# First layer's attention: values stationary with transposed outputs, and probabilities scaled before the transposes

## The edit

The first layer gets its own attention function on each engine. The probabilities are multiplied by the reciprocal of their sum before the transposes (head 0 by DVE, head 1 by ACT). Two units share one product with the values: the values (64 columns) are stationary, the transposed probabilities of the two units (256 columns) move, and head 0 fills PSUM partitions 0 to 63, head 1 partitions 64 to 127. The result is the transposed output, so the transposes and copies ahead of the output projection go; the rows of the output weights are loaded in the order that the transposed output has. On DVE, the work that waits for the exponentials of unit a-1 now stands ahead of the bound of unit a. Beside this, weight tiles that were loaded by two transfers are loaded by one, and the down weights of two experts of the third layer by one instead of two.

```diff
         def k_pieces(src, k, n):
             v = src.rearrange("(k p) n -> p k n", p=P)
-            return [((lambda slot, a=a: ring[:, slot, 0:k * n].rearrange("p (k n) -> p k n", k=k)[:, a:a + k // 2, :]),
-                     v[:, a:a + k // 2, :]) for a in (0, k // 2)]
+            return [((lambda slot: ring[:, slot, 0:k * n].rearrange("p (k n) -> p k n", k=k)), v)]
...
         for j in range(2):
-            proj_tile(k_pieces(d["w_out_ab"][0][:, 512 * j:512 * (j + 1)], 8, 512), 1 if j else 7)
+            rows_of = d["w_out_ab"][0].rearrange("(g c p n) m -> c n g p m", g=2, c=2, p=4)
+            proj_tile([((lambda slot, c=c, g=g: ring[64 * c:64 * c + 64, slot, :].rearrange("q (g p m) -> q g p m", g=2, p=4)[:, g]),
+                        rows_of[c, :, g, :, 512 * j:512 * (j + 1)]) for c in range(2) for g in range(2)], 1 if j else 7)
...
                 else:
-                    parts = [(dst[:, 2048 * q:2048 * q + 2048],
-                              self.w[2][bass.ds(e * 2 + q, 1)].rearrange("o (p j) n -> p (o j n)", p=P))
-                             for q in range(2)]
+                    parts = [(dst.rearrange("p (q n) -> p q n", q=2),
+                              self.w[2][bass.ds(e * 2, 2)].rearrange("q (p j) n -> p q (j n)", p=P))]
...
+        PT2 = [x.rearrange("p (i c n) -> p i c n", i=2, c=2) for x in (WK[:, 2048:4096], V[:, 1024:3072])]
+        OT_AB = HT[:, :].rearrange("p (c n) -> p c n", n=1024)
...
# PE
+            def attend_ab():
+                units = attention[0]
+                n = len(units)
+                def scores(a):
+                    u = units[a]
+                    if a >= 2:
+                        pe.wait_ge(sem("exp_done"), a - 1)
+                    for c in range(2):
+                        ins = pe.matmul(PS[:, 2 * (a % 2) + c, 0:u.nk], lhsT=u.q[c], rhs=u.k[c], start=True, stop=True)
+                    ins.then_inc(sem("s_done"), 1)
+                def probs_T(a):
+                    u = units[a]
+                    pe.wait_ge(sem("pn_dve"), a + 1)
+                    pe.wait_ge(sem("pn_act"), a + 1)
+                    if a:
+                        pe.wait_ge(sem("pt_dve"), a)
+                        pe.wait_ge(sem("pt_act"), a)
+                    for c in range(2):
+                        for j in range(u.nk // P):
+                            ins = pe.transpose(PS[:, 4 + c, j * P:(j + 1) * P], PR[:, a % 2, c, j * P:(j + 1) * P], ident[:, :])
+                    ins.then_inc(sem("pT_done"), 1)
+                def values(q):
+                    u = units[2 * q]
+                    pe.wait_ge(sem("pt_dve"), 2 * q + 2)
+                    pe.wait_ge(sem("pt_act"), 2 * q + 2)
+                    if q:
+                        pe.wait_ge(sem("o_out"), 2 * q)
+                    for j in range(u.nk // P):
+                        for c in range(2):
+                            ins = pe.matmul(PS[64 * c:64 * c + 64, 6, 0:256], lhsT=u.v[c][:, j, :],
+                                            rhs=PT2[q % 2][:, :, c, j * P:(j + 1) * P], start=(j == 0), stop=(j == u.nk // P - 1))
+                    ins.then_inc(sem("pv_done"), 2)
+                for a in range(n + 2):
+                    if a < n:
+                        scores(a)
+                    if 1 <= a <= n:
+                        probs_T(a - 1)
+                    if a - 1 in MOD_IN[0]:
+                        mod_cols(MOD_IN[0][a - 1])
+                    if a >= 3 and a % 2:
+                        values((a - 3) // 2)
+                    if a in MOD_IN[0]:
+                        mod_tile(MOD_IN[0][a])
...
# project_out on PE
-                for t in range(C):
+                for t in range(C if l else 0):
...
-                pe.wait_ge(sem("ot"), OT_AT[l] + C)
+                if l:
+                    pe.wait_ge(sem("ot"), OT_AT[l] + C)
...
# ACT
+            def attend_ab():
+                units = attention[0]
+                n = len(units)
+                for a in range(n + 2):
+                    if a >= 2:
+                        b = a - 2
+                        act.wait_ge(sem("pT_done"), w.next("pT_done"))
+                        if b >= 4:
+                            act.wait_ge(sem("pv_done"), 2 * (b // 2) - 2)
+                        copy(PT2[b // 2 % 2][:, b % 2, 1, 0:units[b].nk], PS[:, 5, 0:units[b].nk]).then_inc(sem("pt_act"), 1)
+                    if 1 <= a <= n:
+                        b = a - 1
+                        act.wait_ge(sem("ri_ready"), b + 1)
+                        act.activation(PR[:, b % 2, 1, 0:units[b].nk], PR[:, b % 2, 1, 0:units[b].nk], ACT.Copy,
+                                       scale=ri[:, b % 2, 1:2]).then_inc(sem("pn_act"), 1)
+                    if a < n:
...
                             # exponentials of unit a, as before
+                    if a in MOD_IN[0]:
+                        mod_raw(MOD_IN[0][a])
...
-            out_T(0, (0, 1, 2, 3))
...
# DVE; bound(u, p) is the function of before
+            def attend_ab():
+                units = attention[0]
+                n = len(units)
+                for a in range(n + 3):
+                    if 2 <= a <= n + 1:
+                        b = a - 2
+                        dve.wait_ge(sem("pT_done"), b + 1)
+                        if b >= 4:
+                            dve.wait_ge(sem("pv_done"), 2 * (b // 2) - 2)
+                        dve.tensor_copy(PT2[b // 2 % 2][:, b % 2, 0, 0:units[b].nk], PS[:, 4, 0:units[b].nk]).then_inc(sem("pt_dve"), 1)
+                    if 1 <= a <= n:
+                        u, p = units[a - 1], (a - 1) % 2
+                        dve.wait_ge(sem("exp_done"), w.next("exp_done"))
+                        if u.sinks is not None:
+                            dve.tensor_tensor(sm[:, p, :], sm[:, p, :], es[:, p, :], ALU.add).then_inc(sem("dve_step"), 1)
+                            dve.wait_ge(sem("dve_step"), w.next("dve_step"))
+                        if a >= 3:
+                            dve.wait_ge(sem("pn_act"), a - 2)
+                        dve.reciprocal(ri[:, p, :], sm[:, p, :]).then_inc(sem("ri_ready"), 1)
+                        dve.wait_ge(sem("ri_ready"), a)
+                        dve.tensor_scalar(PR[:, p, 0, 0:u.nk], PR[:, p, 0, 0:u.nk], ri[:, p, 0:1], None, ALU.mult).then_inc(sem("pn_dve"), 1)
+                    if a < n:
+                        bound(units[a], a % 2)
+                    if a >= 4 and a % 2 == 0:
+                        q = (a - 4) // 2
+                        u = units[2 * q]
+                        dve.wait_ge(sem("pv_done"), w.next("pv_done", 2))
+                        g, h = q // 8, q % 2
+                        dve.tensor_copy(OT_AB[:, u.t, 512 * g + 256 * h:512 * g + 256 * h + 256], PS[:, 6, 0:256]).then_inc(sem("o_out"), 2)
+                dve.wait_ge(sem("o_out"), n)
```

More of the change, by code:

```diff
@@ L245, in moe_tiles @@
             order = [c for c in range(n) if c not in (n - 4, n - 3, n - 1)[0:HELD[m]]]
-            tiles.extend((None, ("used", 96 * m + c + 1)) for c in order)
+            pair = lambda c: m == 2 and (c < 2 or (c < n - 1 and (c - 2) % 3 < 2))
+            tiles.extend(([None] * (2 if pair(c) else 1), ("used", 96 * m + c + 1)) for c in order)
         moe_tiles(0, 96)
@@ L260, in build @@
         wkv = d["w_kv_b_2"][0]
-        proj_tile([((lambda slot, a=a: ring[:, slot, a:a + 512]), wkv[:, a:a + 512]) for a in (0, 512)], 1)
+        proj_tile([((lambda slot: ring[:, slot, 0:1024]), wkv[:, :])], 1)
         mod_tiles(28, 36)
@@ L265, in build @@
         moe_tiles(2, 48)
-        def transfers(n):
-            return 1 if any(a <= n < a + 96 - h for a, h in zip(moe_at[0:2], HELD)) else 2
         def landed_at(n):
-            return 16 * sum(transfers(m) for m in range(n % RING, n + 1, RING))
+            return 16 * sum(len(tiles[m][0]) for m in range(n % RING, n + 1, RING))
         class Moe:
@@ L450, in build @@
         CS = V[:, 3200:3968].rearrange("p (c t) -> p c t", c=3)
-        OT = [QT[:, 0:KC * n * P].rearrange("p (c k t) -> p k c t", c=n, k=KC) for n in (4, 2)]
+        OT = [HT[:, :].rearrange("p (c k t) -> p k c t", c=4, k=KC), QT[:, 0:2048].rearrange("p (c k t) -> p k c t", c=2, k=KC)]
         OT.append(X[:, 2:4, :].rearrange("p a n -> p (a n)").rearrange("p (k c t) -> p k c t", k=KC, t=P))
@@ L497, in mod_part @@
             return (KT if n < 16 else QT)[:, at:at + 512]
-        MODC = PS[:, 6, P:P + 240]
+        MODC = PS[:, 6, 256:496]
         MOD_IN = [{2 + 2 * i: 4 + i for i in range(12)}, {2 + i: 16 + i for i in range(12)}, {1 + i: 28 + i for i in range(8)}]
@@ L518, in build @@
         OR_AT = [0, 8, 12]
-        OT_AT = [0, 4, 6]
+        OT_AT = [None, 0, 2]
         PT_DVE = [0, None, len(attention[0])]
@@ L1023, in expert_out @@
                     x = c - 2 if tail else c
-                    pe.wait_ge(sem(f"landed{mo.slot(x)}"), li * (32 if mo.small else 16) + mo.landed(x))
```

(33 more changed lines are left out.)

## What the kernel has to compute

```python
# kind A (mask and sink) and kind B (neither); q: 64 wide, k and v shared by 4 heads each
s = (q @ k.T) * 0.125 + mask            # tokens of x see 512 keys, tokens of ctx see 256
p = softmax(s)                          # kind A: the sink's logit is one more term of the sum
o = p @ v                               # 64 wide per head
mixed = concat(heads of A, heads of B) @ w_out_ab
x = x + gate * mixed
```

## Baseline

| what | value |
|---|---|
| device time, median of 3 runs | 2249.67 us (2248.37 to 2252.03) |
| the profiled execution's own time | 2251.38 us |
| its span | 2249.6 us |
| busy: PE, DVE, ACT | 1935.2 us (86%), 708.1 us (31%), 376.5 us (17%) |
| chain that ended last, by engine | PE 59%, DMA 26%, DVE 10%, ACT 2% |
| attention of the first layer: first scores, end of the last values | about 153.4 us, about 289 us |
| values times probabilities in all attentions, L865 | 576 PE passes, 74.9 us busy |
| expert matmuls with 64 stationary columns and 256 moving, L990 | 3968 PE passes, 448.5 us busy |
| PE busy and granted clock, 170 to 190 us | 20.00 of 20 us, 1.00 |
| PE busy and granted clock, 280 to 290 us | 7.48 of 10 us, 0.98 |
| PE busy and granted clock, 290 to 310 us | 15.88 of 20 us, 0.76 |
| DMA share, 290 to 310 us | 0.00 |

### Its profile

One profiled execution on the slowest core, in us unless ns is written; L12 is line 12 of the kernel. 1 busy time (PEld: TensorE's weight loads), 2 busy tenths in 40 slices (PEclk: granted clock), 3 DMA queues, 4 the chain that ended last, 5 costly groups with the idle time before them and its releaser, 6 DMA issues.

```text
span 2249.6 us, 30806 instructions
## 1 busy us (share of the span) xinstructions
PE 1935.2 (86%) x12198; PEld 1167.1 (52%) x12198; DVE 708.1 (31%) x1790; ACT 376.5 (17%) x837; POOL 42.7 (2%) x47
## 2 busy tenths in 40 slices
PE   4989988899999997599867998888884976899994
PEld 2437744666666553344434654445552754466652
DVE  1665535311111111761564211011112375422111
ACT  2124421000000000211431110000001122111111
POOL 0000000000000001200000000000001000000001
PEclk9999998899999998799988999999997998899997
DMA  8527503699999996722754899999996436379993
GB/s 270 196 75 244 206 1 124 253 427 427 427 425 428 427 425 265 292 75 75 269 217 162 358 426 428 427 425 429 426 426 218 177 127 247 153 299 424 423 422 127
DMA packets 135698, 656.36 MB, mean 292 GB/s; under 512 B 18632, under 2 KB 24239, under 8 KB 90062
## 3 DMA queue, kind: packets, MB, share of 16 engines
q1 hardware_dynamic: 115984, 621.43, 68.3%
q10 hardware_dynamic: 17342, 25.65, 3.2%
q0 software_dynamic: 2304, 8.39, 1.1%
HBM read 629.22 MB, written 26.21 MB: 291 GB/s over the span
## 4 chain that ended last, share of the span: by engine, by line
PE 59%; DMA 26%; DVE 10%; ACT 2%; issue 2%; POOL 1%; ACTq 0%; SPq 0%; POOLq 0%; DVEq 0%
DMA ring<-in_w_dram 21%; PE PS L990 10%; PE PS L806 8%; PE PS L1031 6%; PE PS L966 6%; PE PS L934 5%; PE PS L998 4%; PE PS L731 3%; DMA ring<-in_w_up_e_dram 3%; PE PS L865 3%; PE PS L835 2%; PE PS L1037 2%; PE PS L850 2%; PE PS L886 1%; PE PS L746 1%
## 5 line engine op out<-in xcount | busy, mean ns | idle before, releaser
L990 PE MATMUL PS<-ring,WK 128*64 128x256 f32 x3968 | 448.5, 381 | 37.3 <-DMA ring<-in_w_dram 34.5
L990 PEld LDWEIGHTS PS<-ring,WK 128*64 128x64 f32 x3968 | 276.6, 137 | 192.4 <-DMA ring<-in_w_dram 52.1
L1973 DVE TENSOR_TENSOR WK<-PS,WK 128x256 f32<-128x256 f32 x80 | 34.0, 424 | 802.7 <-PE PS L990 655.8
L966 PE MATMUL PS<-WK,QT 128*128 128x128 f32 x2048 | 248.7, 282 | 8.3 <-DVE WK L1936 8.3
L966 PEld LDWEIGHTS PS<-WK,QT 128*128 128x128 f32 x2048 | 239.6, 197 | 26.0 <-issue 17.3
L1031 PE MATMUL PS<-ring,WK 128*64 128x512 f32 x1008 | 230.9, 600 | 25.6 <-DMA ring<-in_w_dram 23.7
L806 PE MATMUL PS<-ring,HT 128*128 128x512 f32 x512 | 223.7, 592 | 0.0
L1231 ACT ACTIVATE V<-PS 128x512 f32<-128x512 f32 (+2 forms) x104 | 68.8, 662 | 848.3 <-PE PS L1031 642.2
L806 PEld LDWEIGHTS PS<-ring,HT 128*128 128x128 f32 x512 | 95.4, 190 | 111.0 <-issue 111.0
L1031 PEld LDWEIGHTS PS<-ring,WK 128*64 128x64 f32 x1008 | 71.4, 137 | 144.6 <-issue 135.9
L1962 DVE COPY WK<-PS 128x1024 f32<-128x1024 f32 x48 | 58.8, 1225 | 199.9 <-PE PS L966 199.9
(11 more groups left out here) (284 smaller groups left out, 1659.3 us busy)
## 6 DMA issues: line engine op xcount, KB each, us to landing
ring<-in_w_dram SPq DMA_DIRECT2D x187, 2048.0 KB, 23.8
ring<-in_w_mod_dram SPq DMA_DIRECT2D x48, 1024.0 KB, 7.4
ring<-in_w_gate_e_dram SPq DMA_DIRECT2D x30, 1024.0 KB, 14.4
ring<-in_w_up_e_dram SPq DMA_DIRECT2D x30, 1024.0 KB, 17.0
ring<-in_w_down_e_dram SPq DMA_DIRECT2D x30, 1024.0 KB, 17.6
ring<-in_w_ada_dram SPq DMA_DIRECT2D x24, 1024.0 KB, 7.3
ybuf<-V ACTq DMA_DIRECT2D x128, 128.0 KB, 7.5
ring<-in_w_in_c_dram SPq DMA_DIRECT2D x12, 1024.0 KB, 14.2
```

The lines of the kernel that those rows point to most:

```text
L966: ins = pe.matmul(PS[:, B_T + k // 4, (k % 4) * P:(k % 4) * P + P], lhsT=Q4[:, t, k * P:(k + 1) * P], rhs=PICK[:, t, :], start=(t == 0), s ...
L990: ins = pe.matmul(PS[64 * h:64 * h + 64, B_H1 + g, 0:256], lhsT=XT[:, k, 64 * par:64 * par + 64], rhs=wv[:, k, 256 * h:256 * h + 256], sta ...
```

## Measured

About level: a run takes 0.26% less time than it did.

The new kernel takes 2244.8 us in the median of 20 runs (2236.64 to 2252.32), the one before 2250.57 us (2244.23 to 2254.25): ratio 0.9974, 95% interval 0.9963 to 0.9985, so about 5.8 us faster and about half of the forecast 11 us. The profiled execution took 2240.93 us, with a span of 2239.2 us.

What follows compares the result with a forecast made beforehand. PE was taken as the limit for most of the first layer's attention, DVE's serial loop elsewhere. Attention -6 us, output projection -5 and merged transfers zero sum to -11 us, 2238.7 us; range 2232 to 2246 us.

Steps and rivals of the forecast that it cites:

- TensorE's saving: Values products, first layer's attention: 0.85 us less per long unit, 0.45 per short, 20 us if PE stayed the limit everywhere.
- Attention, forecast -6 us: First layer's attention: gains on plain long and short units, less a loss on the last eight, give -6 us.
- serial loop: DVE in attention: bound, exponentials and scaling follow one another; 3.7 us per plain long unit, under PE's 4.3.
- Short units with sinks: Attention's short units with sinks: they go to about 3.1 us each, a gain of 4.5 us in all.
- plain long ones: Attention's plain long units: DVE's 3.7 us stays under PE's 4.3, a gain of about 4.5 us over eight.
- masked long units: Attention's masked long units: mask, sink and sums lift DVE's loop to about 4.9 to 5.0 us, as before; no gain.
- last eight units with the drain: Attention's last eight units, without modulation tiles: 2.26 us each before, about 2.5 after; with longer drain, 3 us lost.
- Output projection, forecast -5 us: Between the last broadcast's end and the first projection matmul: the removed transposes and their copies save 5 us.
- The clock, named as the way to a slower kernel: Attention and projection start: PE gaps lower the granted clock, costing 12 us or more, about 2251 us; no separate chance.
- merged transfers: Weight tiles loaded by one transfer instead of two: taken as zero gain.

## Afterwards

### Why the prediction was right in direction and twice too large

**The main cause.** The 5.8 us are the saving in the output projection, where 32 transposes and four copies between the last row broadcast and the first projection matmul are gone: 5.1 us in the traces, and with them put back alone the kernel takes 2248.5 us, 0.9999 of the time before (0.9985 to 1.0012). In the traces what the attention lost (3.0 us) is about what TensorE's clock gave back in the two row broadcasts (3.4 us). The larger saving, the paired product with the values, never reached the end: the attention went from 133.8 to 136.8 us although TensorE's products with the values fell from 47.4 to 25.4 us. Most of it went in ScalarE's queue. Each unit's transposes now wait for ScalarE's scaling of the probabilities, and that stands behind the copy of the transposed probabilities and, at 12 of 32 units, behind a 0.60 us copy of a modulation tile that itself waits for TensorE. TensorE's idle time ahead of the transposes rose from 4.6 to 22.2 us, all of it ended by that scaling. With only the modulation copy moved behind the scaling, the attention took 128.9 us and the kernel 2238.19 us. Up to 4.3 us were lost in the attention to TensorE's clock, which was at the lower level for longer than before.

**TensorE's saving, forecast 20 us: right.** 22 us less, at 0.132 us a pass (25.4/192) where the prediction took 0.113 from the expert matmuls. With the paired product alone, no scalings and the old order in the queues, the attention took 118.8 us, 15.0 us under 133.8: so much of the saving shortens the stage when nothing stands ahead of the transposes. The Trainium skill, "TensorEngine Tiling (Array Packing)", section "When to Use Tiling", lists this move, a swap of stationary and streaming operand with two column tiles where the streamed one is 64 wide or less. The trace agrees: 192 passes instead of 384, and 25.4 us instead of 47.4.

**Attention, forecast -6 us: wrong, +3.0 us.** The prediction saw that the new order on VectorE makes bound, exponentials and scaling a serial loop and priced each unit by the longer of that loop and TensorE's work. This step failed, in two ways and with the clock on top.

- The loop with VectorE was not the one that set the pace, and ScalarE's work was put at nothing. With VectorE's work and order unchanged, moving one copy in ScalarE's queue took 7.9 us off the attention. Without the scalings, the new order of both queues costs 1.3 us. The chain that counts runs through two queues in order: TensorE's modulation tile, ScalarE's modulation copy, its copy of probabilities, its scaling, TensorE's transposes, then on TensorE the modulation columns, the values and the next scores. The prediction had no term for work on ScalarE at all beyond the exponentials. The scaling there takes 0.509 us for 256 keys and 0.725 us for 512; leaving it out gave 7.4 us, leaving VectorE's out too 11.0 us, of which up to 1.2 and 3.9 us are the clock.
- A maximum of loops is not the time of a unit when TensorE's own order is part of the loop. Short units with sinks were forecast to gain 4.5 us and lost 0.8 (30.5 to 31.3); plain long ones were forecast to gain 4.5 and gained 2.4 (38.9 to 36.5). (For the short ones the prediction's own price, 0.45 us a unit, would give 3.6.) With the modulation copy later these two groups gained 3.3 and 4.5 us against before: that is the forecast, nearly, and it shows which term was missing. Up to 1.7 us of what the short ones got back is the clock.

The Trainium skill, "PSUM — Partial Sum Buffer", section "Engine vs sequencer instructions", says that the queues of ScalarE and VectorE are strictly first in, first out. By that rule the scaling can't pass the modulation copy; the trace agrees: the reciprocal was ready at 217.27 us, and the scaling began at 217.86, behind copies begun at 217.10 and 217.60.

The masked long units were forecast even and lost 3.8 us (37.7 to 41.5). Up to 2.6 us of it is the clock (4.4 against 1.8 us at most): between 160 and 170 us it was 0.50, against 0.84 before, and the second unit's transposes took 1.94 us and the first modulation tile 3.29 us, against 1.13 and 1.92 in the kernel before. A second stretch at the lower level, near 205 us, falls on the short units and has no counterpart before: a product with the values took 3.08 us there, against 1.95 at the full clock. The last eight units with the drain were forecast 3 us longer and came out 0.8 longer (26.7 to 27.5).

**Output projection, forecast -5 us: right.** The gap of 5.13 us is gone, and comes back as 5.13 us when the work does.

**The clock, named as the way to a slower kernel, in the attention and at the projection: it came in the attention, and in the profiled execution not at the projection.** In the attention the lower level lasted longer than before, which cost up to 4.3 us more by the estimate (half of TensorE's busy time at the lower level, 6.1 against 1.8 us). The two row broadcasts ahead of the projection took 1.98 us each, against 3.77 and 3.62 before: from the first gate row to the end of the second broadcast 6.6 us instead of 10.1, 3.4 us gained. With attention +3.0, the gap -5.1, the broadcasts -3.4 and a start 0.1 us earlier, the projection begins 5.7 us earlier (299.56 against 305.23 us). It isn't shown that the change is what keeps the clock up at the broadcasts: with variants of the new attention both levels were seen after the same 2.7 us wait of TensorE.

That the projection starts 5.7 us earlier in the traces and the medians differ by 5.8 us is in part luck. The spans of the two profiled executions differ by 10.4 us, 4.7 of them behind the projection's start. With the same work there, that part took 1939.6 us in the new kernel, 1941.3 with the transposes put back and 1945.7 with the modulation copy later; the 1944.4 of the kernel before lie inside, so nothing there is shown to come from the merged transfers. And the profiled execution of the new kernel is one of its quick ones: its granted clock over the whole span, 0.946, is the highest of the 20 (one other has it), whose median is 0.941. The five executions at 0.944 or more took 2236.64 to 2240.93 us, the five at 0.939 or less 2245.96 to 2252.32 us. So the 3.4 us at the broadcasts can't be carried over to the median.

### What to carry to other kernels

When a product is made cheaper by moving work ahead of it, write down the queue of every engine in order between two runs of the critical engine's instruction, with what each entry waits for; the maximum over the engines' busy sums misses a copy that waits for the critical engine and stands ahead of the new work. Here the fix costs nothing: put what the critical engine waits for first, and copies that are needed later behind it (7.9 us in this stage). Test a claimed saving by building the cheap product alone; the difference to the full change is the price of its conditions. Before a difference between two traces is put down to the change, look at the granted clock of the same stretches, and at where the profiled execution lies among the others.

### What the runs showed of the hardware

- ScalarE's scaled copy from SBUF to SBUF is slower than its plain copy out of PSUM: 0.725 us against 0.59 us for 128 x 512 float32, 0.509 against 0.38 us for 128 x 256. VectorE's scaling of tiles of the same sizes took 0.487 and 0.354 us.
- The granted clock after a wait of TensorE of the same length, 2.7 us, came out at either level: the row broadcast behind it took 3.77 us with the paired product alone, with 0.55 for the ten microseconds around it, and 1.97 us with both scalings left out and the modulation copy later, with 1.00:

```profile
270.00:280.00 10.00, 5.96 (x17) 2.49 (x14) 4.78 (x8) 2.05 (x2) 0.00 (x0) 1.00 0.00 0
```

- The clock also rose at different times in kernels that do not differ ahead of the attention. The first four modulation tiles took 3.64, 3.64, 3.64 and 3.47 us in the new kernel, and 3.64, 3.39, 1.92 and 1.92 us with the modulation copy of the attention later. The ratio is that of the row broadcasts at the two levels (3.77 to 1.98); the column of the granted clock lists 1.00 for 20 to 30 us in both, so here the durations tell it. The first reduction of the attention began at 156.11 and at 151.39 us. The third tile of each:

```profile
30.94 3.64 PE L734 MATMUL PS<-ring,cond 128*32 128x512 f32 x16
```

```profile
29.77 1.92 PE L734 MATMUL PS<-ring,cond 128*32 128x512 f32 x16
```

The Trainium skill, "TensorE: Matmul & The Clock Gate", section "What's actually happening", says that cold stretches of one and the same kernel differ from run to run (cold is the lower level). The traces agree in so far as equal work and equal waits had different outcomes; no kernel was profiled twice, but the granted clock of the 20 executions of the new kernel, each as a whole, ran from 0.935 to 0.946.
